# Decoder step on one core: prompt attention takes its query tiles from the last to the first

**Profiler page.** How to read it: one execution, slowest core, us unless ns; L and a number is a source line. 1 busy time by engine, 2 the same in 40 slices (tenths; PEclk the granted TensorE clock), 3 DMA queues, 4 the chain that set the end, 5 groups by cost and what they waited for, 6 DMA issues and landing times. The chain is left out here.

```text
span 2588.3 us, 38315 instructions
## 1 busy us (share of the span) xinstructions
PE 2347.5 (91%) x13548; PEld 1976.9 (76%) x13548; DVE 1439.2 (56%) x2711; ACT 506.7 (20%) x1210; POOL 303.5 (12%) x318
## 2 busy tenths in 40 slices
PE   7996899589799899999989959987998989999996
PEld 6874899567597688788778759985667877887885
DVE  1933666445457644567738246655544666445776
ACT  1013111223422211100110221122243212110001
POOL 0700000000231111000216000000003220110010
PEclk9997899799999899999989979997999999999998
DMA  6204999144211132322042159963440103222220
GB/s 197 70 29 126 262 275 252 57 128 131 82 27 34 51 97 82 114 82 82 17 127 66 31 158 268 270 152 98 137 135 28 44 17 98 82 65 73 85 71 35
DMA packets 303372, 273.92 MB, mean 106 GB/s; under 512 B 53826, under 2 KB 298947, under 8 KB 302971
## 3 DMA queue, kind: packets, MB, share of 16 engines
q1 hardware_dynamic: 239912, 203.30, 27.3%
q10 hardware_dynamic: 63314, 68.70, 9.9%
HBM read 262.07 MB, written 18.17 MB: 108 GB/s over the span
## 5 line engine op out<-in xcount | busy, mean ns | idle before, releaser
L447 PE MATMUL psum<-xT,ring 128*128 128x272 f32 x1408 | 327.7, 396 | 20.8 <-PEq L169 20.8
L447 PEld LDWEIGHTS psum<-xT,ring 128*128 128x128 f32 x1408 | 270.0, 192 | 77.4 <-issue 21.3
L1156 DVE STREAM_TRANSPOSE turned<-ring 128x1536 f32<-128x1536 f32 x128 | 222.5, 1765 | 114.0 <-PE psum L1035 80.4
L1035 PE MATMUL psum<-turned,W 128*128 128x128 f32 x2048 | 250.1, 282 | 0.0
L1035 PEld LDWEIGHTS psum<-turned,W 128*128 128x128 f32 x2048 | 242.1, 198 | 0.0
L2536 PE MATMUL psum<-yT,HT 128*128 128x272 f32 x896 | 216.0, 398 | 0.0
L2536 PEld LDWEIGHTS psum<-yT,HT 128*128 128x128 f32 x896 | 172.9, 193 | 36.4
L2667 PE MATMUL psum<-yT,down_sum 128*128 128x272 f32 x768 | 182.3, 393 | 6.2 <-DVE down_sum L3048 4.1
L2667 PEld LDWEIGHTS psum<-yT,down_sum 128*128 128x128 f32 x768 | 145.4, 190 | 37.8 <-DVE down_sum L3048 5.0
L1025 PE MATMUL psum<-yT,turned 128*128 (+1 forms) x1024 | 123.7, 276 | 31.7 <-DVE turned L1156 31.5
L1025 PEld LDWEIGHTS psum<-yT,turned 128*128 128x128 f32 x1024 | 122.7, 196 | 33.7 <-issue 31.6
(11 more groups left out here) (544 smaller groups left out, 3784.6 us busy)
## 6 DMA issues: line engine op xcount, KB each, us to landing
ring<-in_cache_nsa_kv SPq DMA_DIRECT2D x256, 192.0 KB, 5.4
ring<-in_cache_nsa_kv ACTq DMA_DIRECT2D x256, 192.0 KB, 5.2
ring<-in_w_up SPq DMA_DIRECT2D x32, 1024.0 KB, 5.5
HT<-in_w_down SPq DMA_DIRECT2D x32, 1024.0 KB, 5.0
ring<-in_cache_nsa_kv SPq DMA_DIRECT2D x384, 64.0 KB, 1.9
ring<-in_w_in SPq DMA_DIRECT2D x20, 1024.0 KB, 5.2
ring<-in_cache_nsa_kv ACTq DMA_DIRECT2D x128, 64.0 KB, 2.2
HT<-in_w_out SPq DMA_DIRECT2D x8, 1024.0 KB, 4.9
```

What stands on the lines that cost most here:

```text
L447: last = pe.matmul(psum[0:w.shape[1], 2 * (t % 3) + h, 0:HALF], w, S.xT[:, k, h * HALF:(h + 1) * HALF], start=(k == 0), stop=(k == KT - 1))
L1035: last = pe.matmul(out, S.W1[:, c, j, :], turned[:, n % 2, c, :, j % 2, j // 2, :], start=(j == 0), stop=(j == 7))
L1156: dve.transpose(dst.rearrange("p c k f x (j a) -> p (c k f) j x a", a=8), cache[:, g % slots, :, :].rearrange("p j (f d) -> p f j d", d=32 ...
```

**Timings so far.**

| what | value |
|---|---|
| median of 3 executions | 2591.02 us (2586.69 to 2591.98) |
| profiled execution | 2590.22 us, span 2588.3 us |
| TensorE matmul (PE) busy | 2347.5 us, 91% |
| VectorE (DVE) busy | 1439.2 us, 56% |
| ScalarE (ACT) busy | 506.7 us, 20% |
| stage in layer 1 / layer 2, from its `ACTIVATE` records | from 511.3 us / to 1915.2 us |
| `vsel` matmuls of both layers (L1432) | 131.8 us busy, 279 ns each |

**Computes.**

```python
s = jnp.einsum('btkgd,bnkd->bkgtn', qg, kc) * ATT_SCALE + head_bias(rel_bias, d_cmp)
p_cmp = masked_softmax(s, d_cmp >= 0)                       # compressed keys
o_cmp = jnp.einsum('bkgtn,bnkd->btkgd', p_cmp, vc)
...
o_sel = nsa_selected(qg, k_sel, v_sel, top_idx, top_ok, qpos, rel_bias)
...
o_win = nsa_window(qg, kw_all, offset - win_buf.shape[1], qpos, rel_bias)
gates = jax.nn.sigmoid(gate_logits).reshape(B, T, 3, ATT_KV_HEADS, ATT_GROUP, 1)
o = gates[:, :, 0] * o_cmp + gates[:, :, 1] * o_sel + gates[:, :, 2] * o_win
```

**Change tried.** The list of units is built with the query tiles from 3 down to 0 in place of 0 up to 3. Branches and heads keep their order inside a tile. The blocks of the sample sequences keep theirs, and all else in the stage follows the list by position.

```diff
@@ attention_outputs @@
     vwin = sb("vwin", [P, 4, P], ctx=ctx)
     o_s = sb("o_s", [16, NB, P], ctx=ctx)
-    units = [(i, h, br) for i in range(QT) for br in range(3) for h in (0, 2, 1, 3)]
+    units = [(i, h, br) for i in range(QT - 1, -1, -1) for br in range(3) for h in (0, 2, 1, 3)]
     N = len(units)
     sc = sb("sc", [P, 3, 512], ctx=ctx)
     pt = sb("pt", [P, 3, 512], ctx=ctx)
```

**Predicted.** TensorE was taken to bound the stage beside wide units, page loads beside narrow ones. Waits of about 11.9 us for 7.6, 8.6 us more in both layers, put at 8 us, gave 2599 us, between 2592.5 and 2605.

**Outcome.** The kernel needs nearly the same time, 0.3% more.

| | before | after |
|---|---|---|
| median | 2592.23 us (8 executions) | 2600.35 us (8 executions) |
| ratio to before | | 1.003, 95% interval 1.0019 to 1.0041 |
| span of the profiled execution | 2588.3 us | 2599.2 us |
| stage in layer 1, from its first scores to the transpose of `o` | 149.11 us | 153.59 us |
| the same in layer 2 | 150.51 us | 153.78 us |

A forecast was written before the change was run, and what follows sets the result against it.

The forecast's parts named there:

- The early waits go, and the two blocks loaded ahead are spent where loads aren't short: Head of the stage, wide units first: early page waits of 5.5 us vanish; the two preloaded blocks no longer shorten the narrow stretch.
- Four starts of 1.9 us beside the narrowest units, 7.6 us a layer: Tail of the stage: blocks 12 to 15 each wait about 1.9 us for pages beside the narrowest units, 7.6 us.
- 2.1 us a layer beside the second narrowest tile: Page waits beside the second narrowest tile: they stay at 2.1 us (7.6 less 5.5).
- 2.2 us more at the last block: Block 16: about 5.2 us of TensorE's work against 7.60 us of loading adds a wait of some 2.2 us.
- The sum: Page waits of the stage: about 11.9 us for 7.6, 4.3 us more per layer, 8.6 us in both, put at 8.
- The chain of a wide unit stays hidden at the head: Head of the stage: a wide unit's bias, maximum and exponential should stay hidden behind the first thirds; no size given.
- The rival that most of the waits go for good, 2579 us: Tail: loads run ahead beside wide units, most of 14.0 us goes, about 2579 us; faster by over 0.2% given 0.08.

**Why the prediction held, and where its steps missed.**

The forecast was 2599 us, slower by 8 us, because page waits move from the head of the stage to its tail and grow there. Measured: 2600.35 us, 8.1 us slower.

**The main cause.** SyncE's queue sets the pace of the page loads, because issuing one sequence's loads (24 pages, that is two blocks, and one window) takes it about 17.4 us, and TensorE's work for the same two blocks beside narrow units is only some 14 us (17.84 us from block 3 to block 5 of the kernel before, less 3.80 us of waits). Wide tiles at the head hold the two page buffers longer, so SyncE begins the third sequence 6.53 us later than before in layer 1 and 5.87 us later in layer 2. At the end of the stage only 2.58 and 2.22 us of that come back. With all loads after the first two blocks left out, the two orders took 2571.76 and 2572.11 us. With 4 of SyncE's 12 loads of a block given to ScalarE, they took 2575.36 and 2573.53 us beside 2593.57 us before. So the loss is the loads', and within them the issuing's: with half the bytes but as many loads the kernel took 2640.37 us, since one issue then took 469 ns in place of 333.

**The early waits go, and the two blocks loaded ahead are spent where loads aren't short.** Right in kind. Blocks 2 to 4, ahead of which stood units of the widest tile, had no waits. But block 5, ahead of which stood the 31-key units of the second widest tile, waited 0.83 us in layer 1 and 1.77 us in layer 2: widths also change inside a tile, and the prediction had treated a tile as one width.

**Four starts of 1.9 us beside the narrowest units, 7.6 us a layer.** Too high: blocks 12 to 15 waited 6.1 us in layer 1 (0.93, 1.73, 1.36, 2.07) and 5.0 us in layer 2. Ahead of block 12 stood units of the second narrowest tile still.

**2.1 us a layer beside the second narrowest tile.** It was 2.85 us in layer 1 and 1.53 us in layer 2.

**2.2 us more at the last block.** Mis-sized: 0.59 and 1.49 us. The prediction's own figures, 7.60 us of loading less 5.2 us of TensorE's work, give 2.4 us. In layer 1 there were 6.92 us between the two starts (from 648.53 to 656.04 less the wait), since part of block 15 ran at half the clock. In layer 2 there were 6.25 us, of which 1.07 us were a wait for ScalarE, which issued four page loads (1.85 us) before it copied the last probabilities.

**The sum.** The waits were forecast to grow by 8.6 us in both layers and grew by 6.2 us (20.2 for 14.0). The forecast took layer 1's 7.6 us as the waits of both layers before; by layer 2's 6.4 us its sum would have been 9.8 us. The stages still grew by 7.75 us, through two things that the sum didn't hold: TensorE's waits for ScalarE's results grew by about 1 us, nearly all of it the 1.07 us above, and TensorE's busy time grew by 0.69 us. The busy time rose by 1.83 us in layer 1, where the clock fell after a page wait, and sank by 1.14 us in layer 2, where the kernel before had lost more to the clock. So it was partly luck that the total came so close.

**The chain of a wide unit stays hidden at the head.** Right: with the later loads left out, the stages of the two orders differ by 0.7 us in all.

**The rival that most of the waits go for good, 2579 us.** It would have needed loads that run ahead beside wide units. With two buffers they couldn't: SyncE's waits for a free buffer grew from 8.1 to 12.6 us in layer 1: while the wide units ran, it stood still and got no further ahead.

The Trainium skill, page "DMA: Bandwidth & Descriptors", section "Issuing engines are not separate DMA queues", says that loads from several engines run on the same DMA engines, and that issuing from several saves only the time to initiate them, "which is usually small relative to the DMA itself". The runs fit the first half: with more loads given to ScalarE no load landed sooner (median 2.3 us in the first order and 2.4 us in the new one, against 2.0 us in either). For a single load the second half fits too: an issue took 333 ns on SyncE's queue, and the load landed in 2.0 us. But loads overlap on their way and issues follow one another: 24 of them took some 15.5 us of a sequence's 17.4 us. So the time to initiate was the limit here, and sharing it was worth 20 us in the first order (2573.53 for 2593.57 us).

**What to carry to other kernels.**

A stage fed through two buffers can't save up more than two blocks of loads: putting its heavy work first made the issuing queue wait here, and the light work at the end then met a queue that had no time left. Before reordering work around a stream of loads, compare the queue's issue time for one round of buffers (start to start on the issuing engine's timeline) with the work beside it in each stretch; where the queue is the longer, change who issues: here that was worth 20 us, and the order 8 us. Time that such a queue spends waiting at the start was mostly not won back (2.58 of 6.53 us in layer 1).

**What the hardware showed that was not expected.**

A load of half a page took longer to issue than a whole one: 64 partitions of 512 bytes took 469 ns on SyncE's queue and 128 partitions took 333 ns, with the same 2.0 us to landing. Why is open.

After page waits of 1.6 to 2.2 us the clock sometimes fell as well. After the 2.07 us wait in layer 1 of the changed kernel the granted clock fell to 0.50, which is 1.2 GHz, and a third of a block took 2.32 us in place of 1.27. In its layer 2 a wait of 1.55 us ended at 1915.35 us, and the clock stood at 0.50 from 1917.30 to 1919.00 us. In layer 2 of the kernel before it stayed at 1.00 after a wait of 1.86 us, and after the next one, of 2.15 us, which ended at 1814.35 us, it stood at 0.50 from 1818 to 1822 us. It stayed at 1.00 after waits of 1.70, 1.78 and 2.02 us in layer 1. PE in the changed kernel, layer 1, then in the kernel before, layer 2 (window, length, PE busy, granted clock, DMA share, GB/s):

```profile
650.00:652.00 2.00, 2.00 (x11) 0.50 0.35 99
```

```profile
1810.00:1820.00 10.00, 7.86 (x50) 0.81 0.58 164
1820.00:1830.00 10.00, 10.00 (x69) 0.85 0.37 105
```

So a stage that waits in short pieces can lose more than its waits add up to: in the kernel before, the same work kept TensorE busy 138.53 us in layer 2 and 135.64 us in layer 1. What decides whether the clock falls after such a wait stayed open.
